# HGRN gates by a multiplicative scan and tanh-based SiLU instead of a log-space cumulative sum

## The chip, the cores and the metric

The kernel runs on the eight cores of one Trainium2 chip. Each core takes one stream of the prompt group (2048 frames) and two streams of the sample group (32 frames each), with all weights; the cores don't exchange data. The metric is the device time of the slowest core in microseconds.

## The reference

One layer of a streaming encoder: half-step feed-forward, a mixer of a convolution group and an HGRN2 group, cross attention to 256 memory tokens, half-step feed-forward, final norm. What the change touches is the HGRN2 group, four heads of 128 channels. Cut to what matters:

```python
def hgrn_chunk(s0, q, k, v, logf):              # one chunk of 64 frames (32 for the samples)
    g_cum = jnp.cumsum(logf, axis=1)
    g_last = g_cum[:, -1]
    q_dec = q * jnp.exp(g_cum)
    k_dec = k * jnp.exp(-g_cum)
    a = jnp.where(tril, jnp.einsum('bthk,bshk->bhts', q_dec, k_dec), 0.0)
    o = jnp.einsum('bhts,bshv->bthv', a, v) + jnp.einsum('bthk,bhkv->bthv', q_dec, s0)
    k_end = k * jnp.exp(g_last[:, None] - g_cum)
    s1 = s0 * jnp.exp(g_last)[..., None] + jnp.einsum('bshk,bshv->bhkv', k_end, v)
    return s1, o

def hgrn_group(hq, hf, hi, hg, s0, lb, g_norm):
    f = lbh + (1.0 - lbh) * jax.nn.sigmoid(heads(hf))
    q = jax.nn.silu(heads(hq))
    s1, o = hgrn_recurrence(s0, q, 1.0 - f, heads(hi), jnp.log(f))   # hgrn_chunk over the chunks
    o = rms_norm(o, g_norm) * jax.nn.silu(heads(hg))
```

## The kernel before

The core keeps its 2112 rows of x in SBUF as 17 tiles of 128 rows (`xres`) and runs the phases one after the other, with a barrier of all engines between them: `ffn_phase`, `conv_phase`, `hgrn_phase` (together the mixer), `attn_phase`, `ffn_phase`, `final_phase`. A small scheduler, `Sched`, keeps for every tile who wrote and who read it last, and puts semaphore waits ahead of an instruction by that; each engine runs its own list in the order in which the program issued it. The helpers `P`, `A`, `V` and `G` put an instruction on TensorE, ScalarE, VectorE and GpSimd. `A`'s table loads are put in where the set of functions in use doesn't hold the next one.

`hgrn_phase` works in five blocks: four of 512 frames and one of 64 (the two sample streams). For each block `pass_x` first makes the values (`vtm`, L628 and L631) for its tiles, and then, head by head (four heads), 24 matmuls into three PSUM banks, for q, the output gate and the forget gate (L640). Banks 2, 3 and 4 serve even heads, banks 5, 6 and 7 odd ones. Then come the lines that the change rewrites, on 128 channels x 512 frames in f32: SiLU of q (`qs`, L645) and of the output gate (`sgate`, L646), tanh of half the forget gate (`fgt`, L647), an affine step that makes f of it (L648), Ln (L650), a scan along the frames that adds up log f and starts anew at each chunk by a product with `rst` (L651), 1-f (L653), Exp of the sum (`eg`, L655) and of its negative (`gc`, L656), the products `qd` (L657) and `kd` (L659), and on GpSimd a copy of each chunk's last value (`egl`, L661). The tiles `qs`, `fgt`, `logf`, `gc` and `eg` exist once each: the lists hold the same tile twice, and the index `hp` makes no difference.

When all four heads are done, the tile passes start. `pass_y1` transposes `kd` on TensorE (L672), makes the scores and advances the state by its chunks (L698 to L714). `pass_y2` makes the norm of the output (Square at L722, a matmul with ones at L723, Ln at L724, Exp at L725), multiplies by it, by the gain (L727) and by the output gate (L728), and applies the output projection (L733). One tile's `pass_y2`, the next tile's `pass_y1` and the norm of a tile of the next block are interleaved.

Of the kernel before, what the change touches and what calls it, by code (L numbers as in the profile page):

```python
# [9 lines left out]
AF = mybir.ActivationFunctionType  # L10
ALU = mybir.AluOpType
# [198 lines left out]
def build_nc(stop_after=None):  # L210
# [35 lines left out]
    with ExitStack() as st:  # L246
# [307 lines left out]
        def hgrn_phase(ymc):  # L554
            NB = 512
            with ExitStack() as ph:
# [66 lines left out]
                def pass_x(kind, c0, n, tiles):  # L623
                    rows = 128 if kind == "p" else 64
                    XG = [("h_xg", ti) for ti in range(len(tiles))]
                    for ti, t in enumerate(tiles):
                        for k in range(KC):
                            P(lambda e, k=k, ti=ti: e.matmul(bk[1][0:rows, :], lhsT=xg[:, k, ti * 128:ti * 128 + rows], rhs=win[:, k, 1024:1536],  # L628
                                                             start=(k == 0), stop=(k == KC - 1)),
                              XG + [("win", 2)], ["hb1"], signal=(k == KC - 1))  # L630
                        A(lambda e, ti=ti: e.copy(out=vtm[0:rows, ti, :], in_=bk[1][0:rows, :]), ["hb1"], [("vtm", ti)])  # L631
                    rst, rstk = (rstP, "rstP") if kind == "p" else (rstS, "rstS")
                    csz = 64 if kind == "p" else 32
                    nch = n // csz
                    for h in range(4):
                        hp = h % 2
                        b3 = (2, 3, 4) if hp == 0 else (5, 6, 7)
                        for (bi, coff, part) in ((b3[0], 0, 0), (b3[1], 1536, 3), (b3[2], 512, 1)):
                            for k in range(KC):
                                P(lambda e, k=k, h=h, bi=bi, coff=coff: e.matmul(bk[bi][:, 0:n], lhsT=win[:, k, coff + h * 128:coff + (h + 1) * 128],  # L640
                                                                                rhs=xg[:, k, 0:n], start=(k == 0), stop=(k == KC - 1)),
                                  XG + [("win", part)], [bkk[bi]], signal=(k == KC - 1))
                        bq, bg, bf_ = bk[b3[0]], bk[b3[1]], bk[b3[2]]
                        kq, kg, kf = bkk[b3[0]], bkk[b3[1]], bkk[b3[2]]
                        A(lambda e, hp=hp, bq=bq: e.activation(out=qs[hp][:, 0:n], in_=bq[:, 0:n], func=AF.Silu), [kq], ["qs"])  # L645
                        A(lambda e, h=h, bg=bg: e.activation(out=sgate[:, h, 0:n], in_=bg[:, 0:n], func=AF.Silu), [kg], [("sgate", h)])  # L646
                        A(lambda e, hp=hp, bf_=bf_: e.activation(out=fgt[hp][:, 0:n], in_=bf_[:, 0:n], func=AF.Tanh, scale=0.5), [kf], ["fgt"])  # L647
                        V(lambda e, hp=hp, h=h: e.tensor_scalar(out=fgt[hp][:, 0:n], in0=fgt[hp][:, 0:n], scalar1=fc1[:, h:h + 1], scalar2=fc0[:, h:h + 1],  # L648
                                                              op0=ALU.mult, op1=ALU.add), ["fgt", "fc1", "fc0"], ["fgt"])
                        A(lambda e, hp=hp: e.activation(out=logf[hp][:, 0:n], in_=fgt[hp][:, 0:n], func=AF.Ln), ["fgt"], ["logf"])  # L650
                        V(lambda e, hp=hp: e.tensor_tensor_scan(out=gc[hp][:, 0:n], data0=rst[:, 0:n], data1=logf[hp][:, 0:n], initial=0.0,  # L651
                                                               op0=ALU.mult, op1=ALU.add), ["logf", rstk], ["gc"])
                        V(lambda e, hp=hp: e.tensor_scalar(out=fgt[hp][:, 0:n], in0=fgt[hp][:, 0:n], scalar1=-1.0, scalar2=1.0, op0=ALU.mult, op1=ALU.add),  # L653
                          ["fgt", "logf"], ["fgt"])
                        A(lambda e, hp=hp: e.activation(out=eg[hp][:, 0:n], in_=gc[hp][:, 0:n], func=AF.Exp), ["gc"], ["eg"])  # L655
                        A(lambda e, hp=hp: e.activation(out=gc[hp][:, 0:n], in_=gc[hp][:, 0:n], func=AF.Exp, scale=-1.0), ["gc", "eg"], ["gc"])  # L656
                        V(lambda e, hp=hp, h=h: e.tensor_tensor(out=qd[:, h, 0:n], in0=qs[hp][:, 0:n], in1=eg[hp][:, 0:n], op=ALU.mult),  # L657
                          ["qs", "eg"], [("qd", h)])
# [57 lines left out]
                def pass_y2(kind, c0, ti, t, yp, last):  # L716
# [7 lines left out]
                    A(lambda e: e.activation(out=rso[yp][:], in_=v3(pAT), func=AF.Ln, bias=EPS, scale=1.0), [kAT], ["rso"])  # L724
                    A(lambda e: e.activation(out=rso[yp][:], in_=rso[yp][:], func=AF.Exp, scale=-0.5), ["rso"], ["rso"])  # L725
                    V(lambda e: e.tensor_tensor(out=osq[yp][:], in0=v3(po), in1=rso[yp][:], op=ALU.mult), [ko, "rso", "osq"], ["osq"])
                    V(lambda e: e.tensor_tensor(out=osq[yp][:], in0=osq[yp][:], in1=gnb, op=ALU.mult), ["osq", "gn"], ["osq"])  # L727
                    V(lambda e: e.tensor_tensor(out=ymh[yp][:], in0=osq[yp][:], in1=sgate[:, :, lo:lo + 128], op=ALU.mult),  # L728
                      ["osq"] + SG, [("ymh", yp)])
                    for dh, (pb, pk) in enumerate(((pAT, kAT), (pPc, kPc))):  # L730
# [387 lines left out]
```

How the kernel before makes its waits and increments, by code:

```python
            def f(e):  # L192
                for ent in prog[name]:
                    if ent[0] == "wait":
                        e.wait_ge(ent[1], ent[2])
                    else:
                        ins = ent[1](e)
                        if ent[2] is not None:
                            ins.then_inc(ent[2], ent[3])
```

## Time and profile before

| | us |
|---|---|
| median of 2 runs | 2571.91 (2571.78 to 2572.03) |
| the profiled execution, its own time | 2579.72 |
| its span, slowest core | 2578.2 (cores: 2559.4 to 2578.2) |

The profile is of one execution, on its slowest core. Times are in microseconds from the start of the span; PE is TensorE, PEld its weight loads, DVE VectorE, ACT ScalarE, POOL GpSimd. L645 is line 645 of the kernel. Of an operation the form is given as output <- input, partitions x elements. An arrow in square brackets tells how long the engine sat idle ahead of an instruction and what ended that.

### The profile page before, as it was taken

The numbers are of one execution on the slowest core, as the hardware profiler recorded it, in microseconds if no ns is written. First come the engines' busy times: TensorE is split into PE (matmuls) and PEld (weight loads), VectorE is DVE, ScalarE is ACT, GpSimd is POOL, SyncE is SP. The second block draws the span as 40 slices with busy tenths as digits, with TensorE's granted clock in tenths as the row PEclk, the third lists the DMA queues.
The fourth block names the chain that finished last, engine by engine and source line by source line (L and its number), as shares of the span: only waits on it lengthen the run. The fifth ranks groups of instructions, "written<-read, shape, count | busy, mean of one in ns | idle before, by whom it ended". The sixth has DMA issues, their size and how long they took to land.

```text
span 2578.2 us, 26304 instructions; the slowest of 8 cores (2559.4 to 2578.2 us)
## 1 busy us (share of the span) xinstructions
PE 1833.5 (71%) x9354; PEld 841.1 (33%) x9354; DVE 856.3 (33%) x1195; ACT 691.3 (27%) x1194; POOL 68.3 (3%) x95
## 2 busy tenths in 40 slices
PE   0699999994887751675656633477762999999980
PEld 0344444441333330232222212233332444444430
DVE  1343433346121111434353310133333343334353
ACT  3211111104222334434434221533345111111103
POOL 0000000000000000000000000000000000000000
PEclk9999999997888875787877756577775999999995
DMA  9111320102000007000000048000007032131003
GB/s 219 23 28 22 50 34 17 25 1 42 1 1 1 0 13 113 1 0 1 1 0 1 5 89 148 0 1 1 1 1 106 1 50 33 17 50 20 6 1 142
DMA packets 53600, 81.42 MB, mean 32 GB/s; under 512 B 3019, under 2 KB 34507, under 8 KB 53473
## 3 DMA queue, kind: packets, MB, share of 16 engines
q0 software_dynamic: 42272, 53.48, 14.1%
q1 hardware_dynamic: 11201, 26.26, 3.3%
q8 instruction: 78, 1.28, 0.2%
q14 instruction: 49, 0.40, 0.1%
HBM read 121.49 MB, written 11.72 MB: 52 GB/s over the span
## 4 chain that ended last, share of the span: by engine, by line
PE 65%; ACT 12%; DVE 10%; issue 6%; DMA 6%; DVEq 0%; SPq 0%; POOL 0%; ACTq 0%; POOLq 0%
PE ps_pd_f L391 13%; PE ps_pg_f L364 13%; PE ps_pu_f L368 13%; PE ps_c_pc L498 5%; ACT sb_sqj L295 4%; PE ps_hb L733 3%; DVE sb_xnb L302 3%; PE ps_a_pA L1003 3%; PE ps_a_pA L881 2%; DMA sb_xres<-x_in 2%; PE ps_pT_f L306 1%; PE ps_hb L628 1%; PE ps_c_pp L473 1%; DVE sb_xres L395 1%; PE ps_a_pO L987 1%
## 5 line engine op out<-in xcount | busy, mean ns | idle before, releaser
L391 PE MATMUL ps_pd_f<-sb_wd_f,sb_hT_f 128*128 128x512 bf16 x1496 | 372.2, 378 | 21.2 <-DVE sb_xres L395 14.5
L364 PE MATMUL ps_pg_f<-sb_xnT_f,sb_wg_f 128*128 128x512 bf16 (+1 forms) x1760 | 361.8, 349 | 0.0
L368 PE MATMUL ps_pu_f<-sb_xnT_f,sb_wu_f 128*128 128x512 bf16 (+1 forms) x1760 | 359.4, 347 | 0.0
L371 ACT ACTIVATE sb_sg_f<-ps_pg_f 128x512 f32<-128x512 f32 (+1 forms) x220 | 117.3, 533 | 892.1 <-PE ps_pg_f L364 872.4
L395 DVE SCALAR_TENSOR_TENSOR sb_xres<-ps_pd_f,sb_xres 128x512 f32<-128x512 f32 x408 | 280.7, 691 | 111.5 <-PE ps_pd_f L391 108.9
L373 DVE TENSOR_TENSOR sb_hT_f<-sb_sg_f,ps_pu_f 128x512 bf16<-128x512 f32 (+1 forms) x220 | 133.6, 607 | 512.2 <-PE ps_pu_f L368 477.5
L364 PEld LDWEIGHTS ps_pg_f<-sb_xnT_f,sb_wg_f 128*128 128x128 bf16 x1760 | 160.4, 98 | 170.3 <-issue 3.1
L368 PEld LDWEIGHTS ps_pu_f<-sb_xnT_f,sb_wu_f 128*128 128x128 bf16 x1760 | 159.3, 98 | 166.1
L391 PEld LDWEIGHTS ps_pd_f<-sb_wd_f,sb_hT_f 128*128 128x128 bf16 x1496 | 125.2, 96 | 255.3 <-issue 149.6
L302 DVE SCALAR_TENSOR_TENSOR sb_xnb<-sb_xres,sb_rstd,sb_gb 128x1024 bf16<-128x1024 f32 x85 | 109.0, 1282 | 288.9 <-ACT sb_rstd L299 132.4
L498 PE MATMUL ps_c_pc<-sb_ubf,sb_dg 128*128 128x512 bf16 (+1 forms) x620 | 127.8, 371 | 16.2 <-POOL sb_ubf L482 14.3
L306 PE MATMUL ps_pT_f<-sb_idb,sb_xnb 128*128 128x128 bf16 x272 | 34.4, 306 | 130.9 <-DVE sb_xnb L302 130.9
L295 ACT ACTIVATE sb_sqj<-sb_xres 128x1024 bf16<-128x1024 f32 x102 | 107.7, 1056 | 49.2 <-DMA sb_xres<-x_in 15.4
L733 PE MATMUL ps_hb<-sb_wout,sb_ymc 128*128 128x512 bf16 (+1 forms) x136 | 61.5, 507 | 56.3 <-DVE sb_ymh L728 56.3
L640 PE MATMUL ps_hb<-sb_h_xg,sb_win 128*128 128x512 bf16 (+1 forms) x480 | 87.4, 344 | 5.1 <-ACT sb_sgate L646 5.1
L498 PEld LDWEIGHTS ps_c_pc<-sb_ubf,sb_dg 128*128 128x128 bf16 x620 | 57.2, 105 | 82.4 <-issue 32.9
L306 PE MATMUL ps_hb<-sb_idb,sb_xnb 128*128 128x128 bf16 x136 | 30.7, 272 | 59.5 <-DVE sb_xnb L302 59.5
L306 PEld LDWEIGHTS ps_pT_f<-sb_idb,sb_xnb 128*128 128x128 bf16 x272 | 26.3, 137 | 138.9 <-issue 138.9
L1003 PE MATMUL ps_a_pA<-sb_wo,sb_oT 128*128 128x512 bf16 (+1 forms) x272 | 70.4, 427 | 0.8 <-ACT sb_oT L991 0.8
L672 PE MATMUL ps_hb<-sb_idb,sb_kd 128*128 128x128 bf16 (+1 forms) x68 | 10.6, 264 | 83.1 <-DVE sb_kd L659 83.1
L881 PE MATMUL ps_a_pA<-sb_a_xg,sb_wq 128*128 128x512 bf16 (+1 forms) x320 | 63.3, 360 | 2.8 <-ACT sb_a_xg L308 1.4
L640 PEld LDWEIGHTS ps_hb<-sb_h_xg,sb_win 128*128 128x128 bf16 x480 | 41.1, 99 | 50.9 <-issue 5.6
(185 smaller groups left out, 1651.2 us busy)
## 6 DMA issues: line engine op xcount, KB each, us to landing
sb_xres<-x_in SPq DMA_DIRECT2D x4, 2048.0 KB, 26.7
y_out<-sb_yb SPq DMA_DIRECT2D x16, 512.0 KB, 2.7
sb_wg_f<-w1g POOLq DMA_DIRECT2D x5, 1024.0 KB, 8.5
sb_wu_f<-w1u POOLq DMA_DIRECT2D x5, 1024.0 KB, 15.3
sb_wd_f<-w1d POOLq DMA_DIRECT2D x5, 1024.0 KB, 7.9
sb_wg_f<-w2g POOLq DMA_DIRECT2D x5, 1024.0 KB, 11.6
sb_wu_f<-w2u POOLq DMA_DIRECT2D x5, 1024.0 KB, 16.9
sb_wd_f<-w2d POOLq DMA_DIRECT2D x5, 1024.0 KB, 9.9
```

The lines of the kernel that those rows point to most:

```text
L295: A(lambda e, t=t: e.activation(out=sqj[:], in_=xres[:, t, :], func=AF.Square, accum_out=ss[:, t:t + 1]), [("x", t), ("xpad",)], ["sqj", ( ...
L302: V(lambda e: e.scalar_tensor_tensor(out=xnb[par][:], in0=xres[:, t, :], scalar=rstd[:, t:t + 1], in1=gb[:], op0=ALU.mult, op1=ALU.mult), ...
L364: P(lambda e, k=k, fi=fi, b=b: e.matmul(pg[b][:, 0:n], lhsT=wgs[s][:, k, fi * 128:(fi + 1) * 128], rhs=xnT[:, k, c0:c0 + n], start=(k == 0 ...
L368: P(lambda e, k=k, fi=fi, b=b: e.matmul(pu[b][:, 0:n], lhsT=wus[s][:, k, fi * 128:(fi + 1) * 128], rhs=xnT[:, k, c0:c0 + n], start=(k == 0 ...
L371: A(lambda e, b=b: e.activation(out=sg[b][:, 0:n], in_=pg[b][:, 0:n], func=AF.Silu), [("pg", tag, b)], [("sg", tag, b)])
L373: V(lambda e, b=b, fi=fi: e.tensor_tensor(out=hT[par][:, fi, 0:n], in0=sg[b][:, 0:n], in1=pu[b][:, 0:n], op=ALU.mult), [("sg", tag, b), (" ...
L391: P(lambda e, fi=fi, b=b, lc=lc, dh=dh: e.matmul(pd[b][:, :], lhsT=hT[par][:, fi, lc:lc + 128], rhs=wds[s][:, fi, dh * 512:(dh + 1) * 512] ...
L395: V(lambda e, b=b, t=t, dh=dh: e.scalar_tensor_tensor(out=xres[:, t, dh * 512:(dh + 1) * 512], in0=pd[b][:, :], scalar=0.5, in1=xres[:, t, ...
L498: P(lambda e, cc=cc, j=j: e.matmul(pc[cc][:, 0:L], lhsT=dg[:, cc * 31 + j, :], rhs=ubf[:, cc, j:j + L], start=(j == 0), stop=(j == 30)), U ...
L640: P(lambda e, k=k, h=h, bi=bi, coff=coff: e.matmul(bk[bi][:, 0:n], lhsT=win[:, k, coff + h * 128:coff + (h + 1) * 128], rhs=xg[:, k, 0:n], ...
L733: P(lambda e, c=c, lhs=lhs, dh=dh, pb=pb: e.matmul(pb[0:rows, :], lhsT=lhs, rhs=wout[:, c, dh * 512:(dh + 1) * 512], start=(c == 0), stop= ...
L1003: P(lambda e, c=c, ti=ti, rows=rows, dh=dh, pb=pb: e.matmul(pb[0:rows, :], lhsT=oT[:, c, ti * 128:ti * 128 + rows], rhs=wo[:, c, dh * 512: ...
```

## The change

In `pass_x`, SiLU is no longer computed by ScalarE: it makes tanh of half the argument (for q into `qs`, for the output gate into `logf`), and VectorE makes (tanh + 1) x argument of it, reading the argument from PSUM. The factor 1/2 that is then missing is put into the product `qd` and, for the output gate, into the multiplication by the gain in `pass_y2`. The logarithm, the sum and the two exponentials go: a scan multiplies f along the frames. It takes the larger of state x f and a second input that is f at a chunk's first frame and 0 elsewhere; that second input is f x `rst`, made by GpSimd, and the constant `rst` now has ones at the first frames and zeros elsewhere. 1/`eg` is VectorE's reciprocal. 1-f and `kd` move from VectorE to GpSimd.

```diff
--- before.py
+++ after.py
@@ -642,21 +642,24 @@
                                   XG + [("win", part)], [bkk[bi]], signal=(k == KC - 1))
                         bq, bg, bf_ = bk[b3[0]], bk[b3[1]], bk[b3[2]]
                         kq, kg, kf = bkk[b3[0]], bkk[b3[1]], bkk[b3[2]]
-                        A(lambda e, hp=hp, bq=bq: e.activation(out=qs[hp][:, 0:n], in_=bq[:, 0:n], func=AF.Silu), [kq], ["qs"])
-                        A(lambda e, h=h, bg=bg: e.activation(out=sgate[:, h, 0:n], in_=bg[:, 0:n], func=AF.Silu), [kg], [("sgate", h)])
+                        A(lambda e, hp=hp, bq=bq: e.activation(out=qs[hp][:, 0:n], in_=bq[:, 0:n], func=AF.Tanh, scale=0.5), [kq], ["qs"])
+                        A(lambda e, hp=hp, bg=bg: e.activation(out=logf[hp][:, 0:n], in_=bg[:, 0:n], func=AF.Tanh, scale=0.5), [kg], ["logf"])
                         A(lambda e, hp=hp, bf_=bf_: e.activation(out=fgt[hp][:, 0:n], in_=bf_[:, 0:n], func=AF.Tanh, scale=0.5), [kf], ["fgt"])
                         V(lambda e, hp=hp, h=h: e.tensor_scalar(out=fgt[hp][:, 0:n], in0=fgt[hp][:, 0:n], scalar1=fc1[:, h:h + 1], scalar2=fc0[:, h:h + 1],
                                                               op0=ALU.mult, op1=ALU.add), ["fgt", "fc1", "fc0"], ["fgt"])
-                        A(lambda e, hp=hp: e.activation(out=logf[hp][:, 0:n], in_=fgt[hp][:, 0:n], func=AF.Ln), ["fgt"], ["logf"])
-                        V(lambda e, hp=hp: e.tensor_tensor_scan(out=gc[hp][:, 0:n], data0=rst[:, 0:n], data1=logf[hp][:, 0:n], initial=0.0,
-                                                               op0=ALU.mult, op1=ALU.add), ["logf", rstk], ["gc"])
-                        V(lambda e, hp=hp: e.tensor_scalar(out=fgt[hp][:, 0:n], in0=fgt[hp][:, 0:n], scalar1=-1.0, scalar2=1.0, op0=ALU.mult, op1=ALU.add),
-                          ["fgt", "logf"], ["fgt"])
-                        A(lambda e, hp=hp: e.activation(out=eg[hp][:, 0:n], in_=gc[hp][:, 0:n], func=AF.Exp), ["gc"], ["eg"])
-                        A(lambda e, hp=hp: e.activation(out=gc[hp][:, 0:n], in_=gc[hp][:, 0:n], func=AF.Exp, scale=-1.0), ["gc", "eg"], ["gc"])
-                        V(lambda e, hp=hp, h=h: e.tensor_tensor(out=qd[:, h, 0:n], in0=qs[hp][:, 0:n], in1=eg[hp][:, 0:n], op=ALU.mult),
-                          ["qs", "eg"], [("qd", h)])
-                        V(lambda e, hp=hp, h=h: e.tensor_tensor(out=kd[:, h, 0:n], in0=fgt[hp][:, 0:n], in1=gc[hp][:, 0:n], op=ALU.mult),
+                        G(lambda e, hp=hp: e.tensor_tensor(out=gc[hp][:, 0:n], in0=fgt[hp][:, 0:n], in1=rst[:, 0:n], op=ALU.mult), ["fgt", rstk], ["gc"])
+                        V(lambda e, hp=hp: e.tensor_tensor_scan(out=eg[hp][:, 0:n], data0=fgt[hp][:, 0:n], data1=gc[hp][:, 0:n], initial=1.0,
+                                                               op0=ALU.mult, op1=ALU.max), ["fgt", "gc"], ["eg"])
+                        V(lambda e, hp=hp, bq=bq: e.scalar_tensor_tensor(out=qs[hp][:, 0:n], in0=qs[hp][:, 0:n], scalar=1.0, in1=bq[:, 0:n],
+                                                                        op0=ALU.add, op1=ALU.mult), ["qs", kq], ["qs"])
+                        V(lambda e, hp=hp, h=h, bg=bg: e.scalar_tensor_tensor(out=sgate[:, h, 0:n], in0=logf[hp][:, 0:n], scalar=1.0, in1=bg[:, 0:n],
+                                                                             op0=ALU.add, op1=ALU.mult), ["logf", kg], [("sgate", h)])
+                        V(lambda e, hp=hp: e.reciprocal(out=gc[hp][:, 0:n], in_=eg[hp][:, 0:n]), ["eg", "gc"], ["gc"])
+                        G(lambda e, hp=hp: e.tensor_scalar(out=fgt[hp][:, 0:n], in0=fgt[hp][:, 0:n], scalar1=-1.0, scalar2=1.0, op0=ALU.mult, op1=ALU.add),
+                          ["fgt"], ["fgt"])
+                        V(lambda e, hp=hp, h=h: e.scalar_tensor_tensor(out=qd[:, h, 0:n], in0=qs[hp][:, 0:n], scalar=0.5, in1=eg[hp][:, 0:n],
+                                                                      op0=ALU.mult, op1=ALU.mult), ["qs", "eg"], [("qd", h)])
+                        G(lambda e, hp=hp, h=h: e.tensor_tensor(out=kd[:, h, 0:n], in0=fgt[hp][:, 0:n], in1=gc[hp][:, 0:n], op=ALU.mult),
                           ["fgt", "gc"], [("kd", h)])
                         G(lambda e, hp=hp, h=h: e.tensor_copy(out=egl[:, h, 0:nch], in_=eg[hp][:, 0:n].rearrange("p (c j) -> p c j", j=csz)[:, :, csz - 1]),
                           ["eg"], [("egl", h)])
@@ -724,7 +727,8 @@
                     A(lambda e: e.activation(out=rso[yp][:], in_=v3(pAT), func=AF.Ln, bias=EPS, scale=1.0), [kAT], ["rso"])
                     A(lambda e: e.activation(out=rso[yp][:], in_=rso[yp][:], func=AF.Exp, scale=-0.5), ["rso"], ["rso"])
                     V(lambda e: e.tensor_tensor(out=osq[yp][:], in0=v3(po), in1=rso[yp][:], op=ALU.mult), [ko, "rso", "osq"], ["osq"])
-                    V(lambda e: e.tensor_tensor(out=osq[yp][:], in0=osq[yp][:], in1=gnb, op=ALU.mult), ["osq", "gn"], ["osq"])
+                    V(lambda e: e.scalar_tensor_tensor(out=osq[yp][:], in0=osq[yp][:], scalar=0.5, in1=gnb, op0=ALU.mult, op1=ALU.mult),
+                      ["osq", "gn"], ["osq"])
                     V(lambda e: e.tensor_tensor(out=ymh[yp][:], in0=osq[yp][:], in1=sgate[:, :, lo:lo + 128], op=ALU.mult),
                       ["osq"] + SG, [("ymh", yp)])
                     for dh, (pb, pk) in enumerate(((pAT, kAT), (pPc, kPc))):
@@ -1056,10 +1060,10 @@
     s2 = np.arange(64)[:, None]
     t2 = np.arange(64)[None, :]
     tri32 = ((s2 // 32 == t2 // 32) & (s2 <= t2)).astype(np.float32)
-    rst64 = np.ones((128, 512), np.float32)
-    rst64[:, ::64] = 0.0
-    rst32 = np.ones((128, 64), np.float32)
-    rst32[:, ::32] = 0.0
+    rst64 = np.zeros((128, 512), np.float32)
+    rst64[:, ::64] = 1.0
+    rst32 = np.zeros((128, 64), np.float32)
+    rst32[:, ::32] = 1.0
     return dict(ident=ident, tri64=tri64, tri32=tri32, rst64=rst64, rst32=rst32)
```

## Rows read from the trace of the kernel before

**Rows 1.** The page's first part: busy time, share of the span, instructions.

```profile
PE 1833.5 (71%) x9354; PEld 841.1 (33%) x9354; DVE 856.3 (33%) x1195; ACT 691.3 (27%) x1194; POOL 68.3 (3%) x95
```

**Rows 2.** Table by windows: the stretch, its length, busy time by engine, granted clock.

```profile
1038.07:1070.96 32.89, 15.45 (x73) 6.85 (x71) 13.89 (x20) 21.86 (x29) 2.86 (x4) 0.81 0.00 1
```

**Rows 3.** Timeline, ends of the first long block: start, length, instruction, idle before.

```profile
1032.63 20.88 PE L640 MATMUL ps_hb<-sb_h_xg,sb_win 128*128 128x512 bf16 x96
...
1038.07 0.60 ACT L647 ACTIVATE sb_fgt<-ps_hb 128x512 f32<-128x512 f32 x1 [1.09 <-PE ps_hb L640]
...
1070.96 0.59 PE L672 MATMUL ps_hb<-sb_idb,sb_kd 128*128 128x128 bf16 x4 [17.45 <-DVE sb_kd L659]
```

**Rows 4.** Timeline of the third head of that block, tanh to tanh.

```profile
1054.22 0.60 ACT L645 ACTIVATE sb_qs<-ps_hb 128x512 f32<-128x512 f32 x1
...
1055.19 0.61 ACT L647 ACTIVATE sb_fgt<-ps_hb 128x512 f32<-128x512 f32 x1
1055.90 0.55 DVE L648 TENSOR_SCALAR sb_fgt<-sb_fgt,sb_fc 128x512 f32<-128x512 f32 x1 [2.33 <-ACT sb_fgt L647]
1056.52 1.28 ACT L650 ACT_TABLE_LOAD   x1 [0.73 <-DVE sb_fgt L648]
...
1058.62 1.23 DVE L651 TENSOR_TENSOR_SCAN sb_gc<-sb_rstP,sb_logf 128x512 f32<-128x512 f32 x1 [2.17 <-ACT sb_logf L650]
1059.76 0.40 DVE L653 TENSOR_SCALAR sb_fgt<-sb_fgt 128x512 f32<-128x512 f32 x1
...
1060.77 0.69 DVE L657 TENSOR_TENSOR sb_qd<-sb_qs,sb_eg 128x512 bf16<-128x512 f32 x1 [0.62 <-ACT sb_eg L655]
1060.80 0.71 POOL L661 COPY sb_egl<-sb_eg 128x8 f32<-128x8 f32 x1 [7.90 <-ACT sb_eg L655]
...
1063.81 0.61 ACT L647 ACTIVATE sb_fgt<-ps_hb 128x512 f32<-128x512 f32 x1
```

**Rows 5.** Timeline of the sample block: its first head, and the end.

```profile
1477.17 0.23 ACT L647 ACTIVATE sb_fgt<-ps_hb 128x64 f32<-128x64 f32 x1
...
1477.50 0.32 DVE L648 TENSOR_SCALAR sb_fgt<-sb_fgt,sb_fc 128x64 f32<-128x64 f32 x1 [3.52 <-ACT sb_fgt L647]
1477.90 1.28 ACT L650 ACT_TABLE_LOAD   x1 [0.50 <-DVE sb_fgt L648]
...
1479.61 0.29 DVE L651 TENSOR_TENSOR_SCAN sb_gc<-sb_rstS,sb_logf 128x64 f32<-128x64 f32 x1 [1.80 <-ACT sb_logf L650]
...
1496.50 0.61 PE L672 MATMUL ps_hb<-sb_idb,sb_kd 128*64 128x128 bf16 x4 [12.68 <-DVE sb_kd L659]
```

**Rows 6.** Groups by line on ACT: count, busy us, mean ns, idle before.

```profile
L645 ACT ACT_TABLE_LOAD x20 | 25.7, 1283 | 6.5 <-PE ps_hb L640 4.5 <-DVE sb_qd L657 0.2
...
L528 ACT ACT_TABLE_LOAD x5 | 6.4, 1283 | 15.9 <-DVE sb_var_sb L527 15.9
```

**Rows 7.** Timeline of the first tile pass.

```profile
1079.81 0.60 ACT L724 ACTIVATE sb_rso<-ps_hb 128x512 f32<-128x512 f32 x1 [2.29 <-PE ps_hb L723]
...
1082.98 0.68 DVE L685 TENSOR_TENSOR sb_ATm<-ps_hb,sb_tri 128x512 bf16<-128x512 f32 x1
1083.58 0.68 DVE L728 TENSOR_TENSOR sb_ymh<-sb_osq,sb_sgate 128x512 bf16<-128x512 f32 x1
```

**Rows 8.** Groups by line and shape on DVE.

```profile
L395 DVE SCALAR_TENSOR_TENSOR sb_xres<-ps_pd_f,sb_xres 128x512 f32<-128x512 f32 x408 | 280.7, 691 | 111.5 <-PE ps_pd_f L391 108.9 <-DVE sb_xres L395 1.3
...
L942 DVE RECIPROCAL sb_rrec<-sb_rsum 128x4 f32<-128x4 f32 x16 | 2.8, 176 | 14.0 <-ACT sb_memt L930 14.0
...
L653 DVE TENSOR_SCALAR sb_fgt<-sb_fgt 128x64 f32<-128x64 f32 x4 | 0.7, 169 | 0.0
...
L606 DVE TENSOR_TENSOR sb_lbd<-sb_lb 128x4 f32<-128x4 f32 x1 | 0.2, 155 | 0.0
```

**Rows 9.** Groups by line and shape on POOL.

```profile
L482 POOL CAST sb_ubf<-sb_uext 128x512 bf16<-128x512 f32 x16 | 13.3, 843 | 159.0 <-DVE sb_uext L480 159.0
...
L661 POOL COPY sb_egl<-sb_eg 128x2 f32<-128x2 f32 x4 | 0.8, 194 | 86.1 <-ACT sb_eg L655 80.8 <-ACT sb_gc L656 5.2
```

## The prediction

> **What bounds the kernel now.** I began with the page's first part: TensorE is busy for 71% of the span, no other engine for more than 33% [rows 1]. Such a share is a mean over unlike stages, so I took the stretch that the change touches by itself, in the table by windows: the 32.89 us from the first forget-gate tanh of a block (L647) to the first transpose of its tile pass (L672). PE is busy there for 15.45 us, under half of it, and ACT for 21.86 [rows 2]. The block's ends in the timeline say why: PE does the 96 matmuls of all four heads in 20.88 us straight, from 1032.63 to 1053.5, and then sits idle 17.45 us until the DVE product kd (L659) of the last head is there [rows 3]. So this part, `pass_x` after its matmuls, hangs on ACT and DVE. All the edits fall there, but for one DVE multiplication.
>
> The timeline of one head shows how [rows 4]. ACT and DVE hand the work to and fro: tanh at 1055.19, DVE affine at 1055.90, a table load of 1.28 us and Ln, the scan at 1058.62, two Exp, the DVE products, then again a table load for the next head's Silu. The next head's tanh starts at 1063.81, so a head takes 8.62 us. Nothing of the next head runs beside it, because `qs`, `fgt`, `logf`, `gc` and `eg` are one buffer each.
>
> There are four long blocks; the first takes 1070.96 - 1038.07 = 32.89 us [rows 3], so four take 131.6. The sample block (64 columns) takes 1496.50 - 1477.17 = 19.33 us [rows 5]. All that the change can move is these 151 us, under 6% of the span; to take away a third of it would be 2%.
>
> **The change part by part.** *ACT.* Out go, in each of 20 heads, Ln, two Exp, and two table loads of 1.28 us: 20 at L645 [rows 6] and as many at L650, one a head [rows 4]. The three that stay are all Tanh. Today the Tanh runs behind Silu without a load of its own [rows 4], so I price it like Silu at 0.60 us, with one load at the start of a block, as hidden as now: the first L647 of a block still waits 1.09 us for PE [rows 3]. But a load comes back elsewhere: the Ln of the tile pass (L724) has none today, because the set in use when `pass_x` ends is that of Ln and Exp; after the change it is that of Tanh. The conv stage has this pattern, an Ln after another set, and there L528 loads once in each of its 5 groups [rows 6]. ACT sits idle 2.29 us for PE right ahead of L724 [rows 7], and a load starts behind its instruction's wait (L650's at 1056.52, after the affine [rows 4]), so I charge 1.28 us to each of 5 blocks, all on the path. At the least it is nothing, if one set holds Tanh and Ln; that would be 6.4 us less. So 40 loads become 10.
>
> *DVE.* The scan stays one instruction of 1.23 us, and the next DVE instruction starts 1.14 us after it (1058.62 to 1059.76 [rows 4]); max in place of add is priced the same, for no row is nearer. In come two products with a PSUM operand (`qs`, `sgate`); independent products of 0.68 us follow each other every 0.60 us (1082.98 to 1083.58 [rows 7]). Both sit on DVE between the scan and the reciprocal, so both are on the path. The product qd stays at 0.69 us [rows 4], and the edit of L727 costs nothing, because a SCALAR_TENSOR_TENSOR of 128x512 takes the same 0.69 [rows 8].
>
> *The reciprocal, 128x512.* The trace has only one of 128x4, at 176 ns [rows 8]. Low end: one element a step, as in a product, R = 0.69 us. High end: only 136 of the 176 ns are fixed (L653 takes 0.40 us at 512 columns [rows 4] and 169 ns at 64 [rows 8], which leaves 136 at none), so 10 ns an element and R = 5.26 us. The row nearest in shape is the TENSOR_TENSOR 128x4 of L606, 155 ns, of which 4 are its elements [rows 8]; the reciprocal then spends 25 ns on 4 elements, 6.25 each, and R = 0.15 + 512 x 6.25 ns = 3.35 us. I take this; it is my largest uncertainty. The Trainium skill (VectorE: DVE Perf Modes, section "First, the fixed hardware budget") says that Reciprocal is an iterated divide with a repeat count of 8, which speaks against this change; read as 8 cycles of its 0.96 GHz for an element it gives an estimate of 4.4 us, and the sum would come to 2623. No wide reciprocal runs here, so no row yet agrees or disagrees.
>
> *POOL.* It had one copy a head; now it also has f x reset (ahead of the scan), 1-f, and kd (behind the reciprocal). Nearest row: the one-input CAST 128x512 of L482, 0.84 us [rows 9]; two inputs at most double it, 1.69. I take P = 1.25 for each product, the middle. 1-f starts when the scan is done, with two products and the reciprocal as cover (0.60 + 0.60 + 3.27 us); with R = 0.69 it still has 1.8 us, and without cover it would cost up to 1.69 a head. The copy to `egl` runs behind kd, under the next head's tanh and affine (1.33 us), and takes 0.71 at most. That copy tells one thing more: its 8 columns take 0.71 us from 1060.80 and end with the DVE product of 512 columns that began at 1060.77 [rows 4], but 2 columns beside one of 64 take 0.19 [rows 9]. So POOL stands still while DVE reads two SBUF tensors, and kd, released together with qd, will start only behind qd's 0.69 us.
>
> *What is queued behind.* The next tanh of f must wait until kd has read `fgt`; the tanh of q only for qd, so that q's and g's (0.97 us from q's start to f's, 1054.22 to 1055.19 [rows 4]) fit under kd. The cycle of a head, tanh to tanh: 0.71 (to the affine) + 0.62 (from there to the next engine) + P + 0.10 (hop; 0.07 from the affine's end to the load in rows 4) + 1.14 (scan) + 0.60 + 0.60 + (R - 0.08, an overlap as the scan's) + 0.69 (qd) + P + 0.10 = 4.48 + 2P + R = 4.48 + 2.50 + 3.35 = 10.33 us, against 8.62. PE's banks come free later: head 3 needs the `qs` product of head 1, at about 1038.07 + 10.3 + 4.5 = 1053 instead of 1048. Its matmuls (5.2 us, 10.4 at half clock) end by 1064, and its tanh is due at 1069: hidden.
>
> **Sum.** Long blocks: 4 x (4 x 10.33 + 1.28) = 170.4 against 131.6: +38.8 us. Sample block: 0.33 + 0.40 to the next engine and 0.29 for the scan from rows 5, three products at no more than the scan's 0.29, two hops of 0.10, POOL 2 x 0.35 (between the 0.19 copy and 0.84), reciprocal 0.15 + 64 x 6.25 ns = 0.55: 3.34 a head; 4 x 3.34 + 1.28 = 14.6 against 19.33: -4.7 us. Together +34. The profiled execution took 2579.7 us (span 2578.2), 7.8 above the median of the runs shown; I carry the difference over to the median: 2571.9 + 34 = **2606 us**, slower by 1.3%. That is within 2%, about what a measurement of this kernel can tell from no change.
>
> **Rivals.** *The reciprocal runs at one element a step* (R = 0.69). Cycle 7.67, long blocks 127.8 against 131.6, sample block 13.3: -10 us, so 2562, faster. It decides below R = 1.3 us (cycle 8.25, no change). For it: the reciprocal of 128x4 is only 21 ns above a product of 128x4, and two single rows can differ by that for other reasons. Against it: a product of four elements needs no such 21.
> *The reciprocal is at its high end* (R = 5.26). Cycle 12.24, +66: 2638 us. Past R = 4.4 the change is slower by over 2%. For it: the fixed part as fitted to L653. Against it: the 151 ns that L606 leaves as fixed. The Trainium skill's repeat count, above, belongs to this rival.
> *The loads are what counts.* If the new DVE and POOL work hid behind ACT, 30 loads fewer would give 38.5 us: 2533. The Trainium skill (ScalarE: Activation LUTs, section "Table sets: the hidden batching unit") asks for this grouping of calls by set; the trace agrees that each switch in a head costs 1.28 us. Against it: with single buffers there is nothing to hide behind.
> *POOL at its ends*: P = 0.84 gives 2594 (q's and g's tanh then hold the start up a little), P = 1.69 gives 2620.
>
> **Chances.** A reciprocal of 2 to 4.2 us, my forecast: 0.60 (2584 to 2620). Near one element a step: 0.20. Above 4.2: 0.16. Loads alone: 0.04. The range, 2558 to 2628, takes in the first rival and a reciprocal of up to 4.7 us. Faster by over 2% would need 51 of the 151 us: 0.01. Slower by over 2%: 0.14. Within: 0.85.
>
> **What would show it.** Right: 10 table loads in the HGRN stage, 5 of them at L724; a RECIPROCAL 128x512 of about 3.3 us; kd on POOL starting as qd ends; PE waiting for POOL's kd ahead of L672, and 41 us from the first tanh to it. Wrong: a reciprocal of 0.7 us, POOL products far from 1.25 us, kd running beside qd, or an L724 without a load.

## The result, and the profile after

The changed kernel takes 2604.22 us in the median against 2571.97 before (executions on the same chip): a ratio of 1.0124, 95% interval 1.0109 to 1.0140, which is 28 to 36 us more. The forecast was 2606. The profiled execution took 2602.65 us, its span 2600.9.

The page's first part, busy time by engine, after:

```profile
PE 1838.6 (71%) x9354; PEld 840.6 (32%) x9354; DVE 909.5 (35%) x1215; ACT 621.1 (24%) x1104; POOL 117.4 (5%) x155
```

Against [rows 1] ACT is relieved of 70 us, DVE takes up 53 and POOL 49. Such sums don't tell the time, since engines can work at once; the stage does. The first long block in the table by windows (stretch, length, busy time of PE, PEld, DVE, ACT, POOL, granted clock, DMA share, GB/s):

```profile
1038.26:1079.28 41.02, 18.10 (x72) 7.38 (x71) 27.01 (x24) 5.64 (x10) 14.11 (x16) 0.75 0.00 0
```

In [rows 2] this stretch was 32.89 us with ACT busy for 21.86 of it; now it is 41.02 with ACT at 5.64 and DVE at 27.01. ACT is busy for 16.2 us less, DVE for 13.1 and POOL for 11.3 more: the work that ACT gave up is there again on the two others, and longer. The timeline of the third head, which answers to [rows 4], with PE's rows ahead of and behind it:

```profile
1053.28 7.83 PE L640 MATMUL ps_hb<-sb_h_xg,sb_win 128*128 128x512 bf16 x24 [4.76 <-DVE sb_qs L653]
...
1058.75 0.60 ACT L647 ACTIVATE sb_fgt<-ps_hb 128x512 f32<-128x512 f32 x1
1059.46 0.55 DVE L648 TENSOR_SCALAR sb_fgt<-sb_fgt,sb_fc 128x512 f32<-128x512 f32 x1 [1.92 <-ACT sb_fgt L647]
1060.21 1.27 POOL L650 TENSOR_TENSOR sb_gc<-sb_fgt,sb_rstP 128x512 f32<-128x512 f32 x1 [1.42 <-DVE sb_fgt L648]
1061.58 1.23 DVE L651 TENSOR_TENSOR_SCAN sb_eg<-sb_fgt,sb_gc 128x512 f32<-128x512 f32 x1 [1.58 <-POOL sb_gc L650]
1062.72 0.66 DVE L653 SCALAR_TENSOR_TENSOR sb_qs<-sb_qs,ps_hb 128x512 f32<-128x512 f32 x1
1063.03 0.62 POOL L658 TENSOR_SCALAR sb_fgt<-sb_fgt 128x512 f32<-128x512 f32 x1 [1.55 <-DVE sb_eg L651]
1063.30 0.68 DVE L655 SCALAR_TENSOR_TENSOR sb_sgate<-sb_logf,ps_hb 128x512 f32<-128x512 f32 x1
1063.90 3.35 DVE L657 RECIPROCAL sb_gc<-sb_eg 128x512 f32<-128x512 f32 x1
1067.16 0.63 DVE L660 SCALAR_TENSOR_TENSOR sb_qd<-sb_qs,sb_eg 128x512 bf16<-128x512 f32 x1
1067.39 1.51 POOL L662 TENSOR_TENSOR sb_kd<-sb_fgt,sb_gc 128x512 bf16<-128x512 f32 x1 [3.75 <-DVE sb_gc L657]
1067.88 0.60 ACT L645 ACTIVATE sb_qs<-ps_hb 128x512 f32<-128x512 f32 x1 [8.53 <-DVE sb_qd L660]
...
1068.85 0.19 POOL L664 COPY sb_egl<-sb_eg 128x8 f32<-128x8 f32 x1
1069.00 0.60 ACT L647 ACTIVATE sb_fgt<-ps_hb 128x512 f32<-128x512 f32 x1
...
1079.28 0.59 PE L675 MATMUL ps_hb<-sb_idb,sb_kd 128*128 128x128 bf16 x4 [18.17 <-POOL sb_egl L664]
```

Tanh to tanh is 10.25 us instead of 8.62, a third of it in the reciprocal. ACT waits 8.53 us a head. PE waits 18.17 us for the tail on POOL. The groups by line and shape (count, busy us, mean ns, idle ahead), of DVE, POOL and ACT:

```profile
L657 DVE RECIPROCAL sb_gc<-sb_eg 128x512 f32<-128x512 f32 x16 | 53.5, 3345 | 0.0
...
L657 DVE RECIPROCAL sb_gc<-sb_eg 128x64 f32<-128x64 f32 x4 | 2.2, 545 | 0.0
...
L662 POOL TENSOR_TENSOR sb_kd<-sb_fgt,sb_gc 128x512 bf16<-128x512 f32 x16 | 24.0, 1502 | 59.8 <-DVE sb_gc L657 59.8
L650 POOL TENSOR_TENSOR sb_gc<-sb_fgt,sb_rstP 128x512 f32<-128x512 f32 x16 | 20.2, 1264 | 342.1 <-DVE sb_fgt L648 342.1
...
L645 ACT ACT_TABLE_LOAD x5 | 6.4, 1283 | 4.5 <-PE ps_hb L640 4.5
L727 ACT ACT_TABLE_LOAD x5 | 6.4, 1283 | 11.3 <-PE ps_hb L726 11.3
```

Ten loads are left of 40, five of them new ones in the tile pass. The timeline shows the first of these, and, further on, the first head and the end of the sample block [rows 5]:

```profile
1088.12 1.28 ACT L727 ACT_TABLE_LOAD   x1 [2.27 <-PE ps_hb L726]
1089.42 0.60 ACT L727 ACTIVATE sb_rso<-ps_hb 128x512 f32<-128x512 f32 x1
...
1517.37 0.23 ACT L647 ACTIVATE sb_fgt<-ps_hb 128x64 f32<-128x64 f32 x1
...
1518.71 0.29 DVE L651 TENSOR_TENSOR_SCAN sb_eg<-sb_fgt,sb_gc 128x64 f32<-128x64 f32 x1 [0.69 <-POOL sb_gc L650]
1519.16 0.55 DVE L657 RECIPROCAL sb_gc<-sb_eg 128x64 f32<-128x64 f32 x1
...
1520.33 0.22 ACT L647 ACTIVATE sb_fgt<-ps_hb 128x64 f32<-128x64 f32 x1
...
1529.16 0.60 PE L675 MATMUL ps_hb<-sb_idb,sb_kd 128*64 128x128 bf16 x4 [5.57 <-POOL sb_egl L664]
```

The sample block has become shorter, 11.79 us instead of 19.33. Read out of the timelines in the same way, all five blocks of the stage come to this (us; a long block runs from its first L647 to the first transpose of `kd`, a tile pass from there to the next block's first matmul at L628; three kernels of the experiments stand beside):

| | before | after | e4b_no_ln | e9_log_pairs_again | e10_log_two_buffers |
|---|---|---|---|---|---|
| four long blocks | 132.16 | 164.06 | 164.07 | 95.50 | 128.73 |
| their four tile passes | 256.96 | 264.90 | 258.52 | 259.04 | 260.64 |
| sample block | 19.33 | 11.79 | 12.05 | 10.01 | 18.92 |

After against before: +31.9 + 7.9 - 7.5 = +32.3 us, as much as the medians differ (32.25). The two profiled executions themselves differ by 22.7 us in span, because that of before took 10 us longer behind the sample block (1081.7 us against 1071.7), where nothing was changed. Over the eight cores, the median of the stretch from the first L647 to the sample block's first transpose is 458.3 us before and 491.4 after, 33 more.

### The profile page after: what moved, and what is told of

It reads as the page before. It is cut to its first block, busy times and chain, and to the rows that moved or that the text cites. A ratio compares the mean times of both kernels' runs of the same rounds, so it can differ in the third digit from the quotient of the medians.

```text
span 2600.9 us, 26328 instructions; the slowest of 8 cores (2591.3 to 2600.9 us)
## 1 busy us (share of the span) xinstructions
PE 1838.6 (71%) x9354; PEld 840.6 (32%) x9354; DVE 909.5 (35%) x1215; ACT 621.1 (24%) x1104; POOL 117.4 (5%) x155
## 3 DMA queue, kind: packets, MB, share of 16 engines
q8 instruction: 78, 1.28, 0.2%
## 4 chain that ended last, share of the span: by engine, by line
PE 64%; DVE 11%; ACT 10%; issue 7%; DMA 6%; POOL 1%; DVEq 0%; SPq 0%; ACTq 0%; POOLq 0%
PE ps_pd_f L391 13%; PE ps_pg_f L364 13%; PE ps_pu_f L368 12%; PE ps_c_pc L498 5%; ACT sb_sqj L295 4%; PE ps_hb L737 3%; DVE sb_xnb L302 3%; PE ps_a_pA L1007 3%; PE ps_a_pA L885 2%; DVE sb_gc L657 2%; DMA sb_xres<-x_in 2%; PE ps_hb L628 1%; PE ps_pT_f L306 1%; PE ps_c_pp L473 1%; DVE sb_xres L395 1%
## 5 line engine op out<-in xcount | busy, mean ns | idle before, releaser
L391 PE MATMUL ps_pd_f<-sb_wd_f,sb_hT_f 128*128 128x512 bf16 x1496 | 372.2, 378 | 20.5 <-DVE sb_xres L395 13.0
L498 PE MATMUL ps_c_pc<-sb_ubf,sb_dg 128*128 128x512 bf16 (+1 forms) x620 | 126.5, 369 | 16.2 <-POOL sb_ubf L482 14.3
L640 PE MATMUL ps_hb<-sb_h_xg,sb_win 128*128 128x512 bf16 (+1 forms) x480 | 98.5, 371 | 23.2 <-DVE sb_qs L653 19.2
## 6 DMA issues: line engine op xcount, KB each, us to landing
sb_wg_f<-w2g POOLq DMA_DIRECT2D x5, 1024.0 KB, 13.1
```

Of the source, the lines that this page charges most:

```text
L391: P(lambda e, fi=fi, b=b, lc=lc, dh=dh: e.matmul(pd[b][:, :], lhsT=hT[par][:, fi, lc:lc + 128], rhs=wds[s][:, fi, dh * 512:(dh + 1) * 512] ...
L498: P(lambda e, cc=cc, j=j: e.matmul(pc[cc][:, 0:L], lhsT=dg[:, cc * 31 + j, :], rhs=ubf[:, cc, j:j + L], start=(j == 0), stop=(j == 30)), U ...
```

## The experiments

Ratios are to the kernel before on the same chip, with 95% intervals; "against after" is the difference of the ratios times 2572 us, uncertain by 5 to 8 us. Within the trace of the changed kernel the heads of a block repeat to 0.01 us (10.25, 10.24, 10.25). The theory: a head is a serial chain of DVE and POOL work on single buffers, with the reciprocal as its longest link. Rivals: POOL sets the pace, or the loads do.

**Take the reciprocal away.**

```diff
- V(lambda e, hp=hp: e.reciprocal(out=gc[hp][:, 0:n], in_=eg[hp][:, 0:n]), ...
+ V(lambda e, hp=hp: e.tensor_tensor(out=gc[hp][:, 0:n], in0=eg[hp][:, 0:n], in1=eg[hp][:, 0:n], op=ALU.mult), ...
```

> The changed kernel with the reciprocal replaced by a product of the same tile with itself (128x512, one step an element); what is left out is the division, so the outputs are those of other values. Theory (the head's chain adds up, and the reciprocal of 3.35 us is what makes the change slower): the step costs 0.60 us instead of 3.26, a head goes from 10.25 to about 7.6 us, 16 x 2.66 + 4 x 0.33 = 44 us go, 2604 becomes about 2560, faster than the kernel before. Rival (the three products on POOL and their hand-overs set the cycle, the reciprocal runs beside them): a head stays above 9 us and the time above 2585.

Measured 2562.35 us, 0.9948 [0.9929, 0.9968]: about 45 us against after. Two heads in its timeline, tanh to tanh:

```profile
1045.48 0.60 ACT L647 ACTIVATE sb_fgt<-ps_hb 128x512 f32<-128x512 f32 x1
...
1050.62 0.68 DVE L657 TENSOR_TENSOR sb_gc<-sb_eg 128x512 f32<-128x512 f32 x1
...
1053.13 0.60 ACT L647 ACTIVATE sb_fgt<-ps_hb 128x512 f32<-128x512 f32 x1
```

The head falls from 10.25 to 7.65 us, by 2.60 where the instruction is 2.67 shorter, and the kernel gets faster than the one before by half a per cent. So the reciprocal turns a gain into a loss. POOL, whose work is the same, does not set the pace by itself; its two products are links of the chain.

**Leave SiLU on ACT.**

```diff
- ... func=AF.Tanh, scale=0.5), [kq], ["qs"])        (and for the output gate)
+ ... func=AF.Silu), [kq], ["qs"])
- V(... e.scalar_tensor_tensor(out=qs ...   V(... e.scalar_tensor_tensor(out=sgate ...
```

> One part of the change alone: the multiplicative scan and the reciprocal stay, but SiLU of q and of the output gate is again one ScalarE instruction each, and the two VectorE products go. Theory (Silu and Tanh are in one set, so the tanh form of SiLU takes no load away, and its two products of 0.60 us stand on the path): still 5 loads in the head part and 5 in the tile pass, a head 10.25 - 1.18 = 9.07 us, 16 x 1.18 + 1 = 20 us less, about 2584. Rival (the tanh form is what makes the loads go): a load returns with every head, 15 or more loads of 1.28 us on the path, 2604 or above.

Measured 1.0071 [1.0044, 1.0097], about 14 us against after, where 20 were expected. The timeline of its second head:

```profile
1047.56 0.60 ACT L647 ACTIVATE sb_fgt<-ps_hb 128x512 f32<-128x512 f32 x1
...
1050.39 1.22 DVE L651 TENSOR_TENSOR_SCAN sb_eg<-sb_fgt,sb_gc 128x512 f32<-128x512 f32 x1 [1.58 <-POOL sb_gc L650]
1051.71 3.35 DVE L653 RECIPROCAL sb_gc<-sb_eg 128x512 f32<-128x512 f32 x1
...
1056.82 0.60 ACT L647 ACTIVATE sb_fgt<-ps_hb 128x512 f32<-128x512 f32 x1
```

The head takes 9.26 us. With nothing between them the reciprocal, which needs the scan's result, starts 1.32 us after the scan instead of the 1.14 that an independent instruction takes, so 0.99 us a head is saved and not 1.18. The loads stay at 5 and 5: of the table loads the tanh form saves none, since Silu and Tanh follow each other without one. It costs time here, and all loads that went are owed to Ln and Exp.

**All products on DVE.**

```diff
- G(lambda e, hp=hp: e.tensor_tensor(out=gc ...    (and 1-f, kd)
+ V(lambda e, hp=hp: e.tensor_tensor(out=gc ...
```

> The changed kernel with its three products (f x reset, 1-f, kd) on VectorE instead of GpSimd. Theory (a chain): f x reset takes 0.86 instead of 0.76 + 1.37 us, 1-f adds 0.32 behind the reciprocal, kd no longer ends last (the tanh of q and of the gate behind qd do), a head about 9.9 instead of 10.25 us, 5 us less in all, about 2599. Rival (POOL is what costs, by its rate and by blocking): a head at 9 us or below, 2584 or less.

Measured 1.008 [1.0053, 1.0107], about 11 us against after, where 5 were expected. Two heads in its timeline:

```profile
1049.20 0.60 ACT L647 ACTIVATE sb_fgt<-ps_hb 128x512 f32<-128x512 f32 x1
...
1059.03 0.60 ACT L647 ACTIVATE sb_fgt<-ps_hb 128x512 f32<-128x512 f32 x1
```

A head takes 9.82 us (9.9 expected); the block 38.98, because its last head ends sooner than by the cycle. That makes 8.4 us in the four long blocks; the four tile passes are 4.5 us shorter as well (260.4 us), with the same five loads, which the expectation had not in it. On a chain without overlap the move to POOL loses: 1.27 us there for f x reset against 0.69 on DVE.

**Two buffers of each tile; then also the next head's start moved ahead of the reciprocal; then also SiLU on ACT.**

```diff
- qs = [sb(ph, "qs0", [128, NB], F32)] * 2                   (and fgt, logf, gc, eg)
+ qs = [sb(ph, "qs0", [128, NB], F32), f2(osq[0][:])]        (room lent by tiles of the tile pass)
...
+ head_front(0)
+ for h in range(4):
+     head_mid(h)                # scan, the two products, 1-f
+     if h < 3: head_front(h + 1)    # matmuls, tanh, affine, f x reset
+     head_back(h)               # reciprocal, qd, kd, egl
```

> The changed kernel with two copies of the five work tiles, even and odd heads apart (the second copies use room of tiles that the stage does not need then); the order of the instructions is the same. Theory (with one copy the next head can't start, and beyond that the order within each engine's list holds it): the three tanh of the next head run under the reciprocal, but its affine step stands behind qd in VectorE's list and its f x reset behind kd in GpSimd's: 0.75 to 1.36 us less for three of four heads, 9 to 16 us, 2588 to 2595. Rival (the tiles alone are what holds it): the cycle falls to VectorE's own sum of about 6.7 us, 40 us less, about 2564.

Measured 1.0068 [1.0044, 1.0092], about 14 us against after, as expected; the block 37.67. The affine step behind qd is listed as long here, while kd runs on POOL from 1044.41 to 1045.93:

```profile
1044.72 1.49 DVE L650 TENSOR_SCALAR sb_rso<-sb_rso,sb_fc 128x512 f32<-128x512 f32 x1
```

> As the kernel with two copies, and the next head's tanh, affine step and f x reset stand ahead of this head's reciprocal in the lists. Theory: the cycle is VectorE's own work, 1.14 + 0.60 + 0.60 + 0.50 + 3.26 + 0.60 = 6.7 us, up to 7.9 if the next scan has to wait for kd on GpSimd; 28 to 45 us less than 2604, 2559 to 2576. Rival (GpSimd's hand-overs set the cycle): above 9 us a head, 2588 or more.

Measured 1.0007 [0.9996, 1.0017], about 30 us against after, as expected: cycle 7.65 (between reciprocals), near the upper end, block 33.95. Its timeline holds a surprise:

```profile
1043.71 3.35 DVE L670 RECIPROCAL sb_gc<-sb_eg 128x512 f32<-128x512 f32 x1
1043.95 1.27 POOL L652 TENSOR_TENSOR sb_Rt<-sb_rso,sb_rstP 128x512 f32<-128x512 f32 x1 [1.68 <-DVE sb_rso L650]
...
1047.20 1.52 POOL L673 TENSOR_TENSOR sb_kd<-sb_fgt,sb_gc 128x512 bf16<-128x512 f32 x1 [1.99 <-DVE sb_gc L670]
1047.52 2.28 DVE L659 TENSOR_TENSOR_SCAN sb_sqj<-sb_rso,sb_Rt 128x512 f32<-128x512 f32 x1
1048.67 1.12 POOL L675 COPY sb_egl<-sb_eg 128x8 f32<-128x8 f32 x1
...
1051.36 3.34 DVE L670 RECIPROCAL sb_Rt<-sb_sqj 128x512 f32<-128x512 f32 x1
```

The scan lists 2.28 us instead of 1.22 when it starts beside kd, and the 8-column copy behind kd 1.12 instead of 0.19. So part of the overlap is given back: DVE and POOL wait for each other.

> The multiplicative scan with SiLU on ScalarE, two copies of the work tiles and the next head's start ahead of the reciprocal. Theory: VectorE's own work is 1.14 + 0.50 + 3.26 + 0.60 = 5.5 us a head, near the 5.2 us of TensorE's matmuls, up to 6.7 where it waits for kd: 51 to 66 us less than 2604, 2538 to 2553, faster than the kernel before. Rival (the gain is given back in the tile passes or by a lower clock): 2565 or more.

Measured 0.9962 [0.9944, 0.9980], about 42 us against after, where 51 to 66 were expected: a miss. Rows of DVE, and one of ACT, at the block's start:

```profile
1042.75 1.23 DVE L658 TENSOR_TENSOR_SCAN sb_eg<-sb_fgt,sb_gc 128x512 f32<-128x512 f32 x1 [1.58 <-POOL sb_gc L651]
...
1045.10 0.60 ACT L648 ACTIVATE sb_rso<-ps_hb 128x512 f32<-128x512 f32 x1 [1.13 <-PE ps_hb L641]
1045.80 0.55 DVE L649 TENSOR_SCALAR sb_rso<-sb_rso,sb_fc 128x512 f32<-128x512 f32 x1 [1.83 <-ACT sb_rso L648]
1046.26 3.35 DVE L665 RECIPROCAL sb_gc<-sb_eg 128x512 f32<-128x512 f32 x1
...
1050.07 2.29 DVE L658 TENSOR_TENSOR_SCAN sb_sqj<-sb_rso,sb_Rt 128x512 f32<-128x512 f32 x1
...
1052.72 3.34 DVE L665 RECIPROCAL sb_Rt<-sb_sqj 128x512 f32<-128x512 f32 x1
```

The cycle, 6.46 us between reciprocals, is within the 5.5 to 6.7 expected. But the block takes 30.58 us and not the 25.6 to 29.2 that a first head of 9.07 and three cycles of 5.5 to 6.7 would make. The four long blocks are 41.6 us shorter than after, and the four tile passes as long (265.0 us), so the gain was not given back there. What failed is the block's start: the first reciprocal stands in DVE's list behind the second head's affine step, which waited 1.83 us for a tanh for which PE had not made the input, though its own operand was there from about 1044. An instruction that is moved ahead takes its wait with it.

**The load in the tile pass.**

```diff
- A(lambda e: e.activation(out=rso[yp][:], in_=v3(pAT), func=AF.Ln, bias=EPS, scale=1.0), ...
- A(lambda e: e.activation(out=rso[yp][:], in_=rso[yp][:], func=AF.Exp, scale=-0.5), ...
+ A(lambda e: e.activation(out=rso[yp][:], in_=v3(pAT), func=AF.Tanh, scale=1.0), ...
+ A(lambda e: e.activation(out=rso[yp][:], in_=rso[yp][:], func=AF.Tanh, scale=1.0), ...
```

> The changed kernel, but the two functions of the tile pass's norm that follow the matmul with ones (Ln and Exp, L727 and L728) are two Tanh of the same shape. The norm's inverse root is left out by that, so the output is another; what is timed is a tile pass without a table load. My theory: each of the 5 loads at L727 (1.28 us, ACT having waited for PE ahead of it) stands on the path, the ones at L645 at a block's start are hidden, so 5 x 1.28 = 6.4 us less: about 2598 us, ratio to the kernel before about 1.010 instead of 1.0124; the trace has 1 load in the HGRN stage instead of 10, and the tile pass of the first block takes about 65.3 us instead of 66.6. Rival: the loads are hidden behind PE's and DVE's work of the tile pass, the time stays within 2 us of 2604, ratio 1.0124.

An earlier form, with Square in both places, gave no time. This one measured 2595.06 us, 1.0089 [1.0073, 1.0104]: about 9 us against after, where 6.4 were expected. The first L727 now runs as soon as PE has its input:

```profile
1086.81 0.60 ACT L727 ACTIVATE sb_rso<-ps_hb 128x512 f32<-128x512 f32 x1 [2.29 <-PE ps_hb L726]
```

The four tile passes take 258.52 us instead of 264.90 (table above), 6.4 us less where four loads are 5.1 long. So the loads cost time. But 1.6 us is not the price of one: the passes are 2.5, 0.6, 2.7 and 0.5 us shorter, and in e3 the same four passes take 260.4 us with all their loads. What else sets their length isn't shown. At the start of the second to fourth long block the load at L645 was hidden, as expected (15.34 us from L628 to L647 with it and without); ahead of the sample block it was not (4.12 and 2.88).

**The same means on the kernel before.** Log space kept, no reciprocal, two buffers, and the heads in pairs, so that the functions of one table set stand together:

```diff
- for h in range(4):
-     Silu q, Silu g, Tanh f, affine, Ln, scan, 1-f, Exp, Exp, qd, kd, egl
+ for h0 in (0, 2):        # each line for both heads of the pair
+     Silu q, Silu g, Tanh f, affine
+     Ln
+     scan
+     1-f
+     Exp, Exp
+     qd, kd, egl
```

> The kernel before, log space kept and no reciprocal: two copies of the work tiles, and the heads taken in pairs, so that Silu and Tanh of two heads stand together and Ln and Exp of two heads behind them: 4 loads a block instead of 8. Theory (loads and waits within a head are what the kernel before pays for; worked out instruction by instruction, L672 comes 23.8 instead of 32.9 us after the first tanh): 4 x 9.1 + 6 = 42 us less than 2572, about 2530. Rival (the loads are cheap to move but ScalarE and VectorE still hand over one at a time): only the 20 loads go, 26 us less, 2546.

Measured 0.9856 [0.9775, 0.9937], three executions at 2523.9 to 2529.0 us and the profiled one at 2553.2, in which the stages ahead of this one ran some 25 us longer on two cores (first tanh at 1062.99 and 1063.82; on the six others between 1025.8 and 1039.2). The same kernel once more:

> The same kernel as e8_log_pairs, for a tighter interval. My theory: the block takes 23.85 us instead of 32.89 in all four long blocks, about 36 us less and some 6 more or less from the sample block and the tile passes: 2528 to 2534 us, ratio 0.983 to 0.985. The other reading, that the one longer run of e8 (2553) is what this kernel does, would give 0.99 or above.

Measured 2523.58 us, 0.981 [0.9797, 0.9824]: 49 us less than before, a little more than expected, and 81 less than the changed kernel. Its first block by windows:

```profile
1037.60:1061.46 23.86, 15.45 (x73) 6.85 (x72) 12.99 (x20) 16.45 (x25) 1.03 (x4) 0.93 0.00 1
```

and its loads:

```profile
L648 ACT ACT_TABLE_LOAD x10 | 12.8, 1283 | 4.6 <-PE ps_hb L643 4.5
L655 ACT ACT_TABLE_LOAD x10 | 12.8, 1283 | 0.4
```

The first transpose of its tile pass, which answers to the last of [rows 3]:

```profile
1061.46 0.58 PE L685 MATMUL ps_hb<-sb_idb,sb_kd 128*128 128x128 bf16 x4 [8.41 <-DVE sb_kd L672]
```

The block is 9.03 us shorter than in [rows 2]. PE pauses for 8.41 us and not 17.45, and the granted clock of the stretch is 0.93 instead of 0.81. The table's parts come to -36.7 + 2.1 - 9.3 = -43.9 us on the slowest core; over the eight cores the median of the whole stretch, first L650 to the sample block's transpose, falls by 46.3 (458.3 to 412.0). The rest of the 49 isn't assigned.

Which of its two means does it?

> The kernel before, with two buffers of qs, fgt, logf, gc and eg as in e8, but the heads one by one as they were, with both table loads in each head. My theory: the order in pairs and the 20 loads that it saves bring e8's gain, not the buffers. ACT's own list sets the head: its load for the next Silu already starts right behind the second Exp (1061.40, 1061.54 in the kernel before), no buffer is waited for there, so the head stays at 8.6 us, the block at 32.5 to 32.9, and the time within 4 us of 2572: ratio 0.998 to 1.001. Rival: the buffers are what counts; the head then falls towards e8's 6 us, the time to about 2535, ratio 0.986.

Measured 1.0003 [0.9994, 1.0013], with 20 loads at each of the two lines:

```profile
L647 ACT ACT_TABLE_LOAD x20 | 25.7, 1283 | 4.9 <-PE ps_hb L642 4.5
L652 ACT ACT_TABLE_LOAD x20 | 25.7, 1283 | 14.0 <-DVE sb_fgt L650 7.1 <-DVE sb_rso L650 6.8
```

The head falls to 8.4 us, the long blocks are 3.4 us shorter, and the tile passes 3.7 longer: buffers alone bring nothing in sum. ACT's own list with its loads set the pace of the kernel before. The pairs do it, which the buffers only allow. Of the 36.7 us in the long blocks at most 16 x 1.28 = 20.5 are loads taken out (two fewer in each pair of heads); the others, it seems, come from one head's waits being filled with the other's work; no run takes the loads out without the new order.

## Why the prediction was right

**The chain of a head**, term by term, forecast against the third head in the timeline (a hop is the hand-over to the next engine): to the affine 0.71 and 0.71; from there to POOL 0.62 and 0.75; f x reset with its hop 1.35 and 1.37; scan 1.14 and 1.14; two products 1.20 and 1.18; reciprocal less overlap 3.27 and 3.26; qd, kd and hop 2.04 and 1.84. Sum 10.33 and 10.25. Two terms were mis-sized and nearly cancel: the hand-over to POOL takes 0.13 longer than the one to ACT from which it was taken, and the tail is 0.20 shorter.

**The reciprocal** was the largest uncertainty, and the row chosen for it held: 3345 ns at 512 columns and 545 at 64 make (3345 - 545)/448 = 6.25 ns an element, the value read from L942 against L606 [rows 8]. The high end, fitted to a fixed part of L653, and the low one, one element a step, are both out; e1 shows what the low one would have given (2562, as the rival said). The Trainium skill's repeat count of 8 (VectorE: DVE Perf Modes, section "First, the fixed hardware budget"), read as 8 cycles for an element, gave 4.4 us; the runs show 3.35, and the measurement decides.

**POOL.** The product is 1.264 us where 1.25 was put between 0.84 and 1.69. That kd would start only behind qd is half right: it is listed from 0.23 us after qd's start, which by the list was a sign of being wrong (kd running beside qd), but takes 1.51 us. If its own work is the 1.264 of the other product, it begins at 1067.64, 0.15 ahead of qd's listed end. The copy of 8 columns, 0.71 us beside qd in [rows 4], takes 0.19 here with DVE idle (1068.85). So the claim that POOL stands still while DVE reads two SBUF tensors holds to within 0.15 us; the whole tail was charged 0.2 us too much.

**Hidden work.** The matmuls of the fourth head (head 3 of the forecast, which counts from 0) start at 1053.28 (1053 forecast) and are done in 7.83 us, well before their tanh at 1069.00: hidden, as said. So is 1-f, which POOL does under the two products (1063.03 to 1063.65).

**Loads.** Ten, five of them at L727, as forecast. Their price was 1.28 each, all on the path. The four tile passes grew by 7.94 us, 2.8 more than four loads; e4b took 6.4 of it back with the loads, e3 4.5 with the loads kept. So the loads are not hidden, but that they cost 1.28 each is not shown: a tile pass also changes with something else in the kernel, and the forecast had no term for that.

**The sample block** was the worst term: 3.34 us a head forecast, 2.95 measured (11.79/4). The three small products were priced at the scan's 0.29 each, but the reciprocal starts 0.45 us after the scan (1518.71 to 1519.16) with two of them between. That is 1.6 us of gain missed.

**The sum.** The long blocks were forecast at +33.7 us without their loads and came to +31.9 (in part because the forecast took the first block, 32.89 us, four times; two of the four take 33.2), the four tile passes at +5.1 and came to +7.9, the sample block at -6.0 and came to -7.5. Each of the three is off by 1.6 to 2.8 us and they cancel in part: that 2606 lies within 2 us of the median is luck, that it lies near is not. The forecast also held 2% to be about what a measurement of this kernel can tell from no change; the interval here is 0.15% to either side, so 1.2% is a clear loss.

**The rivals.** "The loads are what counts" fell by the chain itself: 30 loads less, and the block is 8.1 us longer. What takes the place of the loads must not be longer than they are. The Trainium skill (ScalarE: Activation LUTs, section "Table sets: the hidden batching unit") asks to group calls by set; e9 agrees, with 20 loads fewer and 49 us less, loads and order together.

## What to carry to other kernels

Price the chain, not the engines: moving work off a busy engine helps only if the new place does it beside something, and one wide reciprocal of 3.35 us costs more than the two table loads (2.57 us) that went with Ln and Exp. Before doing the mathematics another way, look whether the same loads can go by doing two independent pieces in step. When an instruction is moved ahead on an in-order engine, price also the wait that it brings to the front.

## What the runs showed of the hardware

DVE and POOL hold each other up in both directions, by what the other's instruction has left, to within 0.3 us. A blocked instruction is listed as long, not as late. In e6 the scan (two SBUF inputs) was listed at 1047.52 beside kd and took 2.28 us: 1.06 more than its 1.22, which is what kd then had left (to 1048.72) but for 0.14. The copy of 8 columns, listed at 1048.67, took 1.12 and ended at 1049.79, with the scan (1049.80). The Trainium skill (SBUF — State Buffer, section "Who interferes with whom") says that a DVE instruction with two SBUF inputs contends with a GpSimd instruction that reads SBUF, because its second input comes through a read interface that both share, and that this lock is exclusive. The trace agrees, with the 2.28 and the 1.12 us. It shows as well that not only two tensors do it: in e5 the affine step, which reads one SBUF tensor, took 1.49 us beside kd instead of 0.55. The reciprocal, with one as well, didn't: in e6 it took its 3.35 beside f x reset on POOL, and that its 1.27.

As [rows 4] had it, Silu and Tanh share a table set in this kernel (no load between them, e2: 5 loads at L645 and 5 in the tile pass, as in the changed kernel), while Ln behind Tanh costs one each time (L727: five of 1.28 us).
